# The first turn of a gated projection, interleaved with a recurrence's outputs

## What was changed

The order of the S5 stage is changed on every engine. On TensorE the outputs 0 to 3 now come between the chunk sums of tiles 3 to 7, and the first tile of the gated projection ahead of chunk sum 7. Each of the outputs 4 to 7 is cut in its direct and its state part; the high halves of a tile of the gated projection stand between the two, and its low halves behind. The last three tiles of the turn follow. The output order is now 0 to 7, other PSUM banks hold the outputs, the queue loads the output tables earlier, ScalarE takes gelus and splits earlier among its other work, and VectorE makes the low halves of tiles 0 and 1 between its rotations.

```diff
-        S5_OUT = (0, 1, 2, 3, 6, 7, 4, 5)
-        S5_PE = ("A0", "A1", "A2", "A3", "A4", "A5", "C0", "C1", "A6", "A7", "C2", "C3", "C6", "C7", "C4", "C5")
+        S5_OUT = (0, 1, 2, 3, 4, 5, 6, 7)
+        S5_PE = ("A0", "A1", "A2", "A3", "C0", "A4", "C1", "A5", "C2", "A6", "C3", "A7", "C4", "C5", "C6", "C7")
...
@@ -2144,44 +2144,43 @@
             sp.wait_ge(gemm_ready, 2 * SLOTS["s_in"])
             s_w_sp(sp, 0)
             s_w_sp(sp, 1)
+            s_v_sp(sp, 0)
             slot_in(2)
             slot_in(3)
-            s_v_sp(sp, 0)
+            s_v_sp(sp, 1)
             s_u_sp(sp, 0)
             s_u_sp(sp, 1)
+            s_v_sp(sp, 2)
             slot_glu(0)
-            s_v_sp(sp, 1)
             s_u_sp(sp, 2)
             s_u_sp(sp, 3)
+            s_v_sp(sp, 3)
+            slot_glu(1)
             s_w_sp(sp, 2)
-            slot_glu(1)
-            s_w_sp(sp, 3)
             s_u_sp(sp, 4)
             s_u_sp(sp, 5)
+            s_w_sp(sp, 3)
+            s_u_sp(sp, 6)
             s_w_sp(sp, 4)
+            s_u_sp(sp, 7)
             slot_glu(2)
             s_w_sp(sp, 5)
-            s_v_sp(sp, 2)
-            s_u_sp(sp, 6)
-            s_u_sp(sp, 7)
+            s_v_sp(sp, 4)
+            slot_glu(3)
+            s_y_sp(sp, 0)
             s_w_sp(sp, 6)
-            s_w_sp(sp, 7)
-            s_v_sp(sp, 3)
-            s_v_sp(sp, 4)
-            s_y_sp(sp, 0)
             s_v_sp(sp, 5)
             s_y_sp(sp, 1)
+            s_w_sp(sp, 7)
             s_v_sp(sp, 6)
             s_y_sp(sp, 2)
             s_v_sp(sp, 7)
-            s_y_sp(sp, 3)
-            slot_glu(3)
-            for j in range(4, 8):
+            for j in range(3, 8):
                 s_y_sp(sp, j)
             for i in range(4, 8):
                 slot_glu(i)
 
-        Y_BANKS = [bank[i:i + 2] for i in (6, 2, 6, 2, 6, 2, 6, 4)]
+        Y_BANKS = [bank[i:i + 2] for i in (6, 2, 0, 6, 6, 4, 6, 4)]
 
         def s_z_pe(pe, q):
 
@@ -2200,23 +2199,35 @@
 
         def s_y_pe(pe, j):
 
+            s_direct_pe(pe, j)
+            s_state_pe(pe, j)
+
+        def y_dst(j, k, g):
+            return Y_BANKS[j][g][:, 64 * k:64 * k + 64]
+
+        def s_direct_pe(pe, j):
+
             q = S5_OUT[j]
             if j == 1:
                 pe.wait_ge(bank_free, 2 * SLOTS["s_glu"])
             pe.wait_ge(s_st, 2 * q + 2)
             pe.wait_ge(s_vl[j % 2], 32 * (j // 2 + 1))
-            ge(pe, s_out, j - 1)
-
-            def dst(k, g):
-                return Y_BANKS[j][g][:, 64 * k:64 * k + 64]
+            ge(pe, s_out, 4 if j == 4 else j - 1)
+            if j == 5:
+                pe.wait_ge(s_st, 2 * S5Q - 1)
+
             for k in range(4):
                 for g in range(2):
-                    pe.matmul(dst(k, g), tring[j % 4][:, 2 * k + g, :], u2[:, q, 2 * k + g, :], start=(k == 0), stop=False)
+                    pe.matmul(y_dst(j, k, g), tring[j % 4][:, 2 * k + g, :], u2[:, q, 2 * k + g, :], start=(k == 0), stop=False)
+
+        def s_state_pe(pe, j):
+
+            q = S5_OUT[j]
             for k in range(4):
                 for x in range(2):
                     for g in range(2):
                         r = slice(64 * g, 64 * g + 64)
-                        mm = pe.matmul(dst(k, g), vring[j % 4][r, x, k, :], s_s[r, q % 6, x, k, :], start=False, stop=(k == 3 and x == 1))
+                        mm = pe.matmul(y_dst(j, k, g), vring[j % 4][r, x, k, :], s_s[r, q % 6, x, k, :], start=False, stop=(k == 3 and x == 1))
             mm.then_inc(s_pe, 1)
 
         def s5_pe(pe, lots):
@@ -2227,39 +2238,60 @@
             s_z_pe(pe, 0)
             s_z_pe(pe, 1)
             slot_half(pe, 0, 1, x_hi, x_lo)
+            pe_slot_start(pe, base + 3)
+            slot_half(pe, 1, 0, x_hi, x_lo)
             s_z_pe(pe, 2)
+            slot_half(pe, 1, 1, x_hi, x_lo)
             s_z_pe(pe, 3)
-            pe_slot_start(pe, base + 3)
-            for o in range(2):
-                slot_half(pe, 1, o, x_hi, x_lo)
+            s_y_pe(pe, 0)
             s_z_pe(pe, 4)
+            s_y_pe(pe, 1)
             s_z_pe(pe, 5)
-            s_y_pe(pe, 0)
-            s_y_pe(pe, 1)
+            s_y_pe(pe, 2)
             s_z_pe(pe, 6)
+            s_y_pe(pe, 3)
+            glu_part_pe(pe, 0)
             s_z_pe(pe, 7)
-            for j in range(2, 8):
-                s_y_pe(pe, j)
+            for j in range(4, 8):
+                s_direct_pe(pe, j)
+                glu_high_pe(pe, j - 3)
+                s_state_pe(pe, j)
+                glu_low_pe(pe, j - 3)
+
+        def glu_part_pe(pe, j):
+
+            glu_high_pe(pe, j)
+            glu_low_pe(pe, j)
+
+        def glu_high_pe(pe, j):
+
+            q = S5_OUT[j]
+            if j == 0:
+                pe.wait_ge(lo_done, SLOTS["s_glu"] + 2)
+                pe.wait_ge(bank_free, 2 * SLOTS["s_glu"])
+                pe.wait_ge(s_out, 3)
+            pe.wait_ge(s_yh, j + 1)
+            for s in range(2):
+                for o in range(2):
+                    c = slice(q * 256 + o * P, q * 256 + o * P + P)
+                    pe.matmul(bank[2 * s + o][:, :], w_hi[s][:, c], x_hi[:, q, :], start=(j == 0), stop=False)
+                    pe.matmul(bank[2 * s + o][:, :], w_lo[s][:, c], x_hi[:, q, :], start=False, stop=False)
+
+        def glu_low_pe(pe, j):
+
+            q = S5_OUT[j]
+            pe.wait_ge(s_lo, j + 1)
+            for s in range(2):
+                for o in range(2):
+                    c = slice(q * 256 + o * P, q * 256 + o * P + P)
+                    mm = pe.matmul(bank[2 * s + o][:, :], w_hi[s][:, c], x_lo[:, q, :], start=False, stop=(j == S5Q - 1))
+                    if j == S5Q - 1:
+                        mm.then_inc(gemm_ready, 1)
 
         def glu_pe(pe):
-            base = SLOTS["s_glu"]
-            pe.wait_ge(lo_done, base + 2)
-            pe.wait_ge(bank_free, 2 * base)
-            for j, q in enumerate(S5_OUT):
-                pe.wait_ge(s_yh, j + 1)
-                for s in range(2):
-                    for o in range(2):
-                        c = slice(q * 256 + o * P, q * 256 + o * P + P)
-                        pe.matmul(bank[2 * s + o][:, :], w_hi[s][:, c], x_hi[:, q, :], start=(j == 0), stop=False)
-                        pe.matmul(bank[2 * s + o][:, :], w_lo[s][:, c], x_hi[:, q, :], start=False, stop=False)
-                pe.wait_ge(s_lo, j + 1)
-                for s in range(2):
-                    for o in range(2):
-                        c = slice(q * 256 + o * P, q * 256 + o * P + P)
-                        mm = pe.matmul(bank[2 * s + o][:, :], w_hi[s][:, c], x_lo[:, q, :], start=False, stop=(j == S5Q - 1))
-                        if j == S5Q - 1:
-                            mm.then_inc(gemm_ready, 1)
-            turns(pe, 8, 2, slot_body(pe, base, x_hi, x_lo), start=2)
+            for j in range(5, S5Q):
+                glu_part_pe(pe, j)
+            turns(pe, 8, 2, slot_body(pe, SLOTS["s_glu"], x_hi, x_lo), start=2)
 
         def s_u_act(act, q):
 
@@ -2314,22 +2346,23 @@
             s_u_act(act, 5)
             split(base + 4)
             s_decay_act(act, 2)
+            s_u_act(act, 6)
             s_decay_act(act, 3)
-            s_u_act(act, 6)
             s_u_act(act, 7)
             split(base + 5)
-            for q in range(4, 8):
-                s_decay_act(act, q)
-                if q in (6, 7):
-                    s_gelu_act(act, q - 6)
+            s_decay_act(act, 4)
+            s_gelu_act(act, 0)
+            s_decay_act(act, 5)
+            s_gelu_act(act, 1)
+            s_decay_act(act, 6)
+            s_yh_act(act, 0)
             s_gelu_act(act, 2)
-            s_yh_act(act, 0)
-            s_gelu_act(act, 3)
-            for j in range(4, 8):
-                s_yh_act(act, j - 3)
+            s_decay_act(act, 7)
+            for j in range(3, 8):
+                s_yh_act(act, j - 2)
                 s_gelu_act(act, j)
-            for j in range(5, 8):
-                s_yh_act(act, j)
+            s_yh_act(act, 6)
+            s_yh_act(act, 7)
 
         def s5_dve(dve):
 
@@ -2365,12 +2398,18 @@
                     dve.wait_ge(s_pe, pe_done("C", q - 6))
                 dve.scalar_tensor_tensor(s_to[:, 0, :, :], a[:, 0, :, 0:63], 1.0, b[:, 1, :, 0:63], ALU.mult, ALU.subtract)
                 dve.scalar_tensor_tensor(s_to[:, 1, :, :], a[:, 1, :, 0:63], 1.0, b[:, 0, :, 0:63], ALU.mult, ALU.add).then_inc(s_st, 1)
-
-        def s_lo_dve(dve):
-            for j, q in enumerate(S5_OUT):
-                dve.wait_ge(s_yh, j + 1)
-                dve.scalar_tensor_tensor(x_lo[:, q, :], ych[j % 2][:, :], 1.0, x_hi[:, q, :].bitcast(F32),
-                                         ALU.mult, ALU.subtract).then_inc(s_lo, 1)
+                if q in (5, 6):
+                    s_lo_dve(dve, q - 5)
+
+        def s_lo_dve(dve, j):
+            q = S5_OUT[j]
+            dve.wait_ge(s_yh, j + 1)
```

(8 more changed lines are left out.)

## The program it belongs to

```python
def _s5_mixer(h, w_in, lam_re, lam_im, log_dt, b_re, b_im, c_re, c_im, d, w_glu, b_glu):
    u = (h @ w_in).astype(f32)
    ...
    def block_step(carry, u_blk):
        bu = jnp.einsum('btgh,gph->btgp', u_blk.astype(jnp.complex64), b_bar)
        _, hs = lax.associative_scan(_s5_combine, (a_elems, bu), axis=1)
        hs = hs + a_pow[None] * carry[:, None]
        y = jnp.einsum('btgp,ghp->btgh', hs, c_mat).real
        return hs[:, -1], y
    ...
    y = ys.transpose(1, 0, 2, 3, 4).reshape(bsz, L, S5_WIDTH) + d.astype(f32) * u
    g = jax.nn.gelu(y)
    ab = g @ w_glu.astype(f32) + b_glu.astype(f32)
    val, gate = jnp.split(ab, 2, axis=-1)
    return (val * jax.nn.sigmoid(gate)).astype(h.dtype)
```

## The kernel as it stood

| what | before |
| --- | --- |
| median of three runs | 2893.9 us (2893.82 to 2895.8) |
| the profiled execution, span | 2892.4 us |
| TensorE matmul busy | 2713.7 us (94%) |
| VectorE busy | 1517.5 us (52%) |
| ScalarE busy | 1056.7 us (37%) |
| GpSimd busy | 1170.4 us (40%) |
| share of the chain that ended last | TensorE 75%, VectorE 6%, issue 3% |
| HBM read and written | 308.56 MB and 22.64 MB |

### Profiler output for the unedited kernel

How to read it: one execution, slowest core, us unless ns; L and a number is a source line. 1 busy time by engine, 2 the same in 40 slices (tenths; PEclk the granted TensorE clock), 3 DMA queues, 4 the chain that set the end, 5 groups by cost and what they waited for, 6 DMA issues and landing times.

```text
span 2892.4 us, 36257 instructions
## 1 busy us (share of the span) xinstructions
PE 2713.7 (94%) x13759; PEld 2230.5 (77%) x13759; DVE 1517.5 (52%) x2077; ACT 1056.7 (37%) x1467; POOL 1170.4 (40%) x512
## 2 busy tenths in 40 slices
PE   7998799999999889999977999999999998999998
PEld 6877578888778567888866877888878786788887
DVE  4473357769582575645576266444454564232224
ACT  4643324343432553333332213222245674133222
POOL 3334144444434203444432044454434656444442
PEclk9999889999999899999988699999999998999999
DMA  4332122444323204555336436554223331223222
GB/s 128 103 88 80 37 87 87 131 140 137 117 88 129 70 25 150 183 164 198 120 106 204 139 95 209 184 186 140 90 79 111 110 102 52 94 81 102 97 92 73
DMA packets 364150, 333.11 MB, mean 115 GB/s; under 512 B 40624, under 2 KB 340080, under 8 KB 363888
## 3 DMA queue, kind: packets, MB, share of 16 engines
q1 hardware_dynamic: 329856, 264.03, 29.7%
q10 hardware_dynamic: 34160, 67.22, 6.6%
HBM read 308.56 MB, written 22.64 MB: 115 GB/s over the span
## 4 chain that ended last, share of the span: by engine, by line
PE 75%; DVE 6%; issue 3%; ACT 3%; POOL 1%; DMA 0%; ACTq 0%; DVEq 0%; SPq 0%; POOLq 0%
PE bank L246 19%; PE bank L248 19%; PE bank L247 19%; PE bank L260 3%; PE bank L265 3%; PE bank L261 3%; PE bank L2219 1%; PE bank L2214 1%; PE bank L1643 1%; PE bank L361 1%; DVE xt L404 0%; PE bank L887 0%; DVE sq_x L331 0%; DVE prob L1726 0%; PE bank L2773 0%
## 5 line engine op out<-in xcount | busy, mean ns | idle before, releaser
L236 POOL TENSOR_TENSOR w_lo<-w_raw,w_hi 128x1024 fp32r<-128x1024 f32 x400 | 1008.7, 2543 | 1489.9 <-ACT w_hi L207 1482.1
L246 PE MATMUL bank<-x_hi,w_hi 128*128 128x512 f32 x2032 | 803.7, 396 | 11.1 <-POOL w_lo L236 7.4
L247 PE MATMUL bank<-x_lo,w_hi 128*128 128x512 f32 x2032 | 795.8, 392 | 0.0
L248 PE MATMUL bank<-x_hi,w_lo 128*128 128x512 f32 x2032 | 795.5, 391 | 0.0
L207 ACT ACTIVATE w_hi<-w_raw 128x2048 fp32r<-128x2048 f32 x208 | 398.0, 1914 | 889.6 <-PE bank L248 789.8
L246 PEld LDWEIGHTS bank<-x_hi,w_hi 128*128 128x128 f32 x2032 | 384.9, 189 | 95.1 <-issue 13.9
L247 PEld LDWEIGHTS bank<-x_lo,w_hi 128*128 128x128 f32 x2032 | 384.9, 189 | 81.3 <-issue 2.2
L248 PEld LDWEIGHTS bank<-x_hi,w_lo 128*128 128x128 f32 x2032 | 384.5, 189 | 81.0
L246 PE MATMUL bank<-m_hi,w_hi 128*128 128x512 f32 x384 | 149.6, 390 | 0.0
L248 PE MATMUL bank<-m_hi,w_lo 128*128 128x512 f32 x384 | 149.4, 389 | 0.0
L247 PE MATMUL bank<-m_lo,w_hi 128*128 128x512 f32 x384 | 149.4, 389 | 0.0
(11 more groups left out here) (459 smaller groups left out, 4266.6 us busy)
## 6 DMA issues: line engine op xcount, KB each, us to landing
w_raw<-in_mlp_w SPq DMA_DIRECT2D x128, 512.0 KB, 4.5
ada_w<-in_ada_w ACTq DMA_DIRECT2D x96, 512.0 KB, 5.0
w_raw<-in_f_w_up SPq DMA_DIRECT2D x88, 512.0 KB, 5.2
w_raw<-in_m_w_in SPq DMA_DIRECT2D x40, 512.0 KB, 4.8
w_raw<-in_a_w_in SPq DMA_DIRECT2D x32, 512.0 KB, 5.0
w_raw<-in_f_w_down SPq DMA_DIRECT2D x32, 512.0 KB, 4.1
w_raw<-in_w_kv SPq DMA_DIRECT2D x16, 512.0 KB, 4.1
w_raw<-in_s_w_glu SPq DMA_DIRECT2D x16, 512.0 KB, 5.2
```

Of the source, the lines that this page charges most:

```text
L236: op = pool.tensor_tensor(w_lo[s][:, part], w_raw[s][:, part], w_hi[s][:, part].bitcast(F32), ALU.subtract)
L246: pe.matmul(dst, hi_l, hi_r, start=start, stop=False)
L247: pe.matmul(dst, hi_l, lo_r, start=False, stop=False)
L248: return pe.matmul(dst, lo_l, hi_r, start=False, stop=stop)
```

## A guess before measuring

TensorE was taken to bound the kernel. Gaps 8 us, full clock 13.4 us and slow outputs inside waits 6 us sum to 27 us; forecast 2866 us, 8 in 10 between 2852 and 2882, faster 0.88.

## Measured

New time over old: 0.9898, so faster.

| what | before | after |
| --- | --- | --- |
| median | 2894.85 us (4 runs, 2893.82 to 2896.92) | 2865.56 us (4 runs, 2863.45 to 2872.34) |
| the profiled execution, span | 2892.4 us | 2861.7 us |
| mean granted clock of TensorE | 0.948 | 0.956 |

The ratio after to before is 0.9898, with a 95% interval of 0.9884 to 0.9912: 29 us less, 1.0%.

What follows compares the result with a forecast made beforehand.

Steps and rivals of the forecast that it cites:

- four outputs return to the full clock: In S5, four outputs run beside wide matmuls, which should hold the full clock: 4 x 3.35 = 13.4 us.
- the filled gaps: First four outputs, moved between the z products, fill TensorE's 7.29 and 5.21 us gaps: about 12 us, less some 4.
- 4 for new waits: Some 4 us deducted for new TensorE waits on tables, with DMA already 0.84 to 0.90 busy and loads reordered.
- two slow outputs that would run inside waits: In S5, two more outputs at half clock now run inside waits for tables, worth about 6 us.
- the first four outputs fill both gaps: Outputs moved between the z products fill TensorE's idle 7.29 us at 1548 and 5.21 us at 1579.
- The reason that was given for the full clock: 512-column matmuls of the first gated turn restore the clock within 2.8 us; outputs beside them should hold it.
- the other half of the forecast's argument: Behind the second gap, a stream of 64-column matmuls does not restore the clock; six outputs took 7.2 us each.
- The way to no gain: Table waits drop the clock, short wide bursts never raise it; all from 1558 at half, no gap won: 2896 us.

## Review

### Why the prediction was right

The forecast was 2866 us, and the kernel took 2865.56 us. The main cause of the gain is that TensorE waits less, and then runs less of its work at half clock, in the stretch from the first chunk sum to the end of the gated projection's first turn: it fell from 123.9 to 96.9 us, 27.0 of the 30.7 us between the two profiled executions (29 us between the medians). TensorE's waits between its instructions there fell from 20.4 us (3.84 + 7.29 + 5.21 + 4.02) to 8.7 us; the other 15.3 us are the same instructions at a higher granted clock. How the clock came back was shown by a run: with the 12 wide (512-column) matmuls of the turn's first tile put behind the last four outputs instead of ahead of them, these outputs took 7.2 us each again, and the stretch grew by 14.8 us.

- The forecast said that four outputs return to the full clock, 4 x 3.35 = 13.4 us. They did: outputs 4 to 7 took 3.7 to 3.9 us each instead of 7.2.
- It gave the filled gaps 8 us (12 us, less 4 for new waits), and 6 us more for two slow outputs that would run inside waits, 14 us together. The waits fell by 11.7 us, and the 1.9 us beyond the four outputs' 13.4 came from chunk sums and projection matmuls at a higher clock. Together that is 13.6 us. With the whole turn put back behind the outputs, so that only the filled gaps remained, the stretch was 10.8 us shorter than before.
- The size of that part was right, its reason was not, and that is luck in part. The forecast said that the first four outputs fill both gaps, those of 7.29 and 5.21 us. But the 7.29 us stood ahead of chunk sum 3, and no output stands there. In front of chunk sums 2 and 3 the changed kernel has the last weight slot of the input projection, which stood behind chunk sum 3 before; the waits ahead of these two fell from 11.1 to 1.2 us. Ahead of chunk sums 5, 6 and 7, where the outputs came in, they fell only from 9.2 to 7.5 us, with 5.50 us of it a new wait, where the forecast had left 4 us for all new ones. No run made one of these moves without the other, so what each is worth in time stays open.
- The reason that was given for the full clock was wrong in one part, that the outputs need wide matmuls beside them to hold it. With outputs 4 to 7 back to back and none between them the stretch was 98.3 us, and each output still took 3.86 us. What was needed stands ahead of them: the 12 wide matmuls of the turn's first tile. With those, too, put behind the outputs, the stretch was 113.1 us. This agrees with the other half of the forecast's argument, that 64-column work does not bring the clock back: TensorE was busy without a gap from 1586.88 to 1626.83 us there and stayed at half, until the first wide matmuls.
- The way to no gain, that short bursts of wide matmuls never raise the clock, did not come about: the first burst, begun at half clock at 1591.91, was at full clock by 1594.86.
- The clock alone is worth as much in the old order: 36 wide matmuls with no use, put into the two last gaps of the kernel before, made it faster, 2883.5 us against 2896.3 (ratio 0.9956, 0.9939 to 0.9973), and its stretch 14.0 us shorter.
- The old order of the table queue under the new order on TensorE cost 3.1 us in the stretch, so the order of the loads mattered little; the largest wait that remained, 5.50 us ahead of chunk sum 5, is one on a chunk table. Its load could start only at 1566.96, when a rotation on VectorE ended.

The two profiled spans differ by 30.7 us, 3.7 more than the stretch. Between the end of the turn and the end of the kernel, where no instruction was changed, six kernels took between 1227.5 and 1234.4 us. The difference is of that size, and nothing was run to attribute it.

### What to carry to other kernels

When a stage of small matmuls runs at half clock behind a wait, a dozen wide matmuls from the next stage, moved ahead of it, can be worth more than the work they stand for: here 12 of them, put ahead of four outputs, took 14.8 us off. Finer interleaving must then earn its place by itself; here it earned nothing. Filling a wait and recovering the clock are two gains (10.8 us by filled gaps alone, 14.0 us by the clock alone); leaving out one at a time shows what each is worth, and a burst of useless wide matmuls in a gap is a cheap probe for the second. When several pieces of work move at once, write down which piece stands in front of which wait: here the sum came out although most of the waiting was taken by a piece that the forecast had not counted.

### What the runs showed of the hardware

TensorE was busy here for long at half clock. With the whole turn put behind the outputs, it had matmuls without a gap for 40 us (1586.88 to 1626.83) at half clock, 1.2 of 2.4 GHz (granted share 0.50 from 1580 to 1620), all of them 64 columns wide; with the 512-column ones behind them it was at full within 4.7 us (at 1631.56 one took 0.23 us). The Trainium skill, "TensorE: Matmul & The Clock Gate", Part 1, says that the default state is throttled and that activity releases it. The trace agrees for wide matmuls, and differs for a busy stretch of narrow ones. The two kinds differ in more than their columns: the operands of the narrow ones are declared float32 in the kernel, those of the wide ones float32r, and no run tells the two differences apart.

Once at full clock, the same narrow work kept it for 16.5 us, to its end, in the kernel with the outputs together. In the kernel before with wide work in its gaps the clock fell after 19.6 us of it that had two waits of 0.49 and 0.62 us in them.

A rotation on VectorE took longer while GpSimd worked. The rotation that held back the load behind the 5.50 us wait has two instructions that took 2.57 and 3.26 us; GpSimd ran two instructions of about 2.5 us, which split a weight slot, from 1558.76 to 1563.69 us. The timeline of VectorE and that of GpSimd, kernel after:

```profile
1558.57 0.42 DVE L2389 SCALAR_TENSOR_TENSOR s_g<-rot,rot 128x256 f32<-128x256 f32 x1
1558.91 2.57 DVE L2390 SCALAR_TENSOR_TENSOR s_g<-rot,rot 128x256 f32<-128x256 f32 x1
1561.52 3.26 DVE L2392 TENSOR_TENSOR_SCAN s_sc<-rho,s_g 128x512 f32<-128x512 f32 x1
...
1568.92 1.23 DVE L2392 TENSOR_TENSOR_SCAN s_sc<-rho,s_g 128x512 f32<-128x512 f32 x1
```

```profile
1558.76 4.93 POOL L236 TENSOR_TENSOR w_lo<-w_raw,w_hi 128x1024 fp32r<-128x1024 f32 x2 [7.92 <-ACT w_hi L207]
```

The same forms took 0.42 and 1.23 us elsewhere, so each of the two lost some 2 us, 4.2 us together, by which the load behind the wait went out later. That the overlap is the cause is read from the two timelines; no run took it away. The change did not bring this in: in the kernel before, two such instructions beside GpSimd took 2.98 and 2.66 us. The Trainium skill, "SBUF — State Buffer", section "SBUF: two separate sides", says that a VectorE instruction with two inputs in SBUF and a GpSimd instruction that reads it exclude each other for the whole instruction. The trace agrees in size: the losses, 2.15 and 2.03 us, are a little under one GpSimd instruction each.
